# A decoder-trunk step on one Trainium2 core: the first expert pair's down products moved ahead of the second pair's gate and up products, and the third pair's down weights loaded ahead of the fourth pair's gates and ups

## Chip, core and metric

The kernel runs on one NeuronCore of one Trainium2 chip. The metric is the device time of one execution in microseconds (us), as the median of several runs; beside it stands one execution that was taken with the hardware profiler. Engines are named as the profile names them: PE (TensorE), DVE (VectorE), ACT (ScalarE), POOL (GpSimd), SP (SyncE, which here only issues DMAs).

## What is computed

One step of a two-layer decoder trunk (model width 1024) for 256 prompt tokens and 64 sample tokens, 320 in all. Each layer is a mixer (mLSTM with short convolution in layer 0, differential attention in layer 1), then attention over a memory, then a mixture of experts. The change touches the mixture alone:

```python
# per layer: 4 groups of 8 experts; a token takes one group, and two experts in it
for g in range(N_GROUPS):
    h = silu(einsum('nd,edf->nef', x, w_gate[g])) * einsum('nd,edf->nef', x, w_up[g])
    y = y + einsum('nef,efd->nd', h * gate[:, g, :, None], w_down[g])
```

w_gate and w_up of an expert are 1024x256 and w_down is 256x1024, all float32: 1 MiB each, 3 MiB an expert, 96 MiB a layer for 32 experts. Each of them is read once a layer.

## The kernel before, in words

The 32 experts of a layer are worked off as 16 pairs (p or q = 0 to 15). Tokens are sorted by expert into slots, at most 64 slots an expert here (the program has a branch for more, `rounds` = 5; the one that runs has `rounds` = 1, and then `TURN[rounds]` is 12). For a pair q, PE runs `up(q)` (L2368: 64 matmul instructions, gates first, ups second), `weigh` and `select` (L2383, L2392), `combine` of an earlier pair (L2414: adds its rows back to the tokens), `transpose_h(q)` (L2454) and `down(q, half)` twice (L2445: 8 instructions each). ACT and DVE turn the products of `up` into `hg` and copy its transpose into `hT` (`to_hidden`, L2535); `y_high` (ACT, L2531) and `y_low` (DVE, L2585) split the products of `down` into two half-precision parts, from which `combine` reads.

The order on each engine is written out by hand. For q from 1 to 12, `down(q - 1)` stands behind `transpose_h(q)`, so PE has the former pair's down products to run while ACT copies the transpose that `down(q)` and `up(q + 1)` wait for.

The first pairs are special, since the tokens are still being gathered into slots. `gather_first` gives pair 0 its 64-slot tiles; `gather_next` gives the first 256 slots; `gather_rest(k)` (L2345) gives the other 448 slots, one bank of PSUM for each of nine k. Its banks are copied into `xg` by ACT (k even, L2504) and DVE (k odd, L2578). k = 0 and 1 stand ahead of `up(1)`; k = 2 to 8 stand behind `up(1)` and `select(1)`.

POOL copies the tokens of each expert out of `xg` into `xe` (L2636, two copies a pair, two buffers). `up(q)` waits for `xe_ready` of its pair and for `ht_ready` of the former one. The copies for pair 2 wait until all nine parts of `gather_rest` are in `xg`:

```python
            if q == (2 if rounds == 1 else 1):
                pool.wait_ge(S["xg_act"], 11 * l + 11)
                pool.wait_ge(S["xg_dve"], 6 * l + 6)
```

Weights: SP issues all weight loads of the mixture in one queue, in the order in which they stand, each as two DMAs of 1 MiB: gates (into `gu[g % 2, :, 0]`), ups (`gu[g % 2, :, 1]`) and downs (`dws[g % 2]`) of a pair. All three are double buffers, so each load waits for the pair two before it: gates for `gu_half` (the first up instruction of that pair on PE has gone, hence its gate products are done), ups for `gu_used` (`weigh` of that pair), downs for `dw_used` (DVE has got to `y_low(q, 1)` of that pair, L2584). SP waits in order, so a load that waits holds up those behind it. Before the mixture starts, gates, ups and downs of pairs 0 and 1 are loaded without a wait. Behind them stand gates and ups of pair 2, then gates and ups of pair 3, downs of pair 2, gates and ups of pair 4, downs of pair 3, and so on; from p = 12 on the downs of a pair stand ahead of the next pair's gates and ups.

Of the kernel before, what the change touches and what calls it, by code (L numbers as in the profile page):

```python
# [132 lines left out]
def build(nc, a, o):  # L133
# [305 lines left out]
    def _(sp):  # L439
# [70 lines left out]
        for name, n in STREAM:  # L510
            u0 = UNIT[name][0]
            start = 0
            if name == "memk0":
                load_first()
            if name in ("memk0", "memv0"):
                continue
            if name == "qkv":
                load_units(name, 1, 2, MATRIX["qkv_v"])
                load_units(name, 2, 4, MATRIX["qkv_k"])
                start = 4  # L520
            if name in ("memo0", "out_c", "memo1"):
                load_units(name, 0, 1)
            if name == "out_c":
                sp.wait_ge(S["tr_ev"], G_Y)
                sp.dma_start(o["p_k"][0, 0].rearrange("(t p) h m d -> p t (h m d)", p=128), ktok3[:, 0:2, :]
                             ).then_inc(S["out_direct"], 16)
                sp.dma_start(o["s_k"][0].rearrange("b i h m d -> (b i) (h m d)"), ktok3[0:64, 2, :]
                             ).then_inc(S["out_direct"], 16)
                load_keys("d", 2)
                sp.wait_ge(S["out_direct"], 32)  # L530
                sp.wait_ge(S["out_mem"], 96)
                load_values("d", 1)
                load_values("d", 2)
            if name not in ("memo0", "out_c", "memo1"):
                load_units(name, start, n // 2)
            kind = {"memq0": "m0", "memo0": "m0", "qkv": "d", "out_c": "d", "memq1": "m1", "memo1": "m1"}.get(name)
            if name == "memq0":
                sp.wait_ge(S["out_c"], 16 * 10)
                sp.wait_ge(c_out[0], 32)
                sp.wait_ge(c_out[1], 32)  # L540
                sp.wait_ge(S["in_lo"], sum(IN["out_a"]))
                sp.wait_ge(S["out_mem"], 64)
            if name == "qkv":
                sp.wait_ge(gu_used, NPAIR)
                sp.wait_ge(S["small_in"], SMALL)
            if name == "memq1":
                sp.wait_ge(S["bpv_ev"], 2 * NB)
            if name in ("memq0", "qkv", "memq1"):
                load_keys(kind, 0)
                load_keys(kind, 1)  # L550
                load_values(kind, 0)
                if kind != "d":
                    load_values(kind, 1)
                    load_values(kind, 2)
            if name in ("memo0", "out_c", "memo1"):
                for b in range(2, NB):
                    if b > 2 or kind != "d":
                        load_keys(kind, b)
                    if b + 1 < NB:
                        load_values(kind, b + 1)  # L560
                    if b + 1 == NB:
                        load_units(name, 1, 2)
            if name in ("memo0", "memo1"):
                l = int(name[-1])
                sp.wait_ge(S["bpv_ev"], B0[kind] + NB)
                sp.wait_ge(S["ppv_ev"], 4 + 12 * l)
                load_up(l, 0)
                load_up(l, 1)
                load_down(l, 0)
                load_down(l, 1)  # L570
                load_up(l, 2)
                for p in range(2, NPAIR):
                    if p >= TURN[1]:
                        load_down(l, p)
                    if p + 1 < NPAIR:
                        load_up(l, p + 1)
                    if p < TURN[1]:
                        load_down(l, p)
                if l == 0:
                    sp.wait_ge(gu_used, NPAIR - 1)  # L580
                    for s in range(2):
                        load(UNIT["qkv"][0] + s, s, early8(s), MATRIX["qkv_v"](s))
                    sp.wait_ge(dw_used, NPAIR)
                else:
                    final_sp(sp)
# [1702 lines left out]
    def moe_pe(pe, l, rounds):  # L2288
# [46 lines left out]
        def gather_rest(k0, k1):  # L2335
            pe.wait_ge(S["pk_ready"], 4 * l + 4)
            for k in range(k0, k1):
                if k == 0:
                    pe.wait_ge(S["pt_ev"], l + 1)
                if k in (2, 3, 6, 8):  # L2340
                    pe.wait_ge(S["xg_dve"], 6 * l + {2: 1, 3: 2, 6: 3, 8: 4}[k])
                else:
                    pe.wait_ge(S["xg_act"], 11 * l + {0: 3, 1: 4, 4: 6, 5: 7, 7: 8}[k])
                for n, (x, i) in enumerate(PARTS):
                    last = nc.tensor.matmul(ps[:, RBANK[k % 5], 0:SR], x[:, i, k, :], pk[:, i, S1:NSLOT],  # L2345
                                            start=(n == 0), stop=(n == 4))
                last.then_inc(S["xg_ps"], 1)
# [26 lines left out]

        def weigh(q):
            p = q // rounds
            if q >= 2:
                pe.wait_ge(M["y_lo"], 2 * q - (2 if q <= TURN[rounds] else 0))
            if q == 0:
                pe.wait_ge(S["xg_act"], 11 * l + 3)  # L2380
                pe.wait_ge(S["pt_ev"], l + 1)
            for j in range(2):
                last = nc.tensor.matmul(ps[64 * j:64 * j + 64, Y1, T:T + 1], xe[:, q % 2, j, KD, :],  # L2383
                                        ident[:, 2 * p + j:2 * p + j + 1], start=True, stop=True,
                                        skip_group_check=True)
            if q and q % rounds == rounds - 1:
                last.then_inc(gu_used, 1)
# [42 lines left out]
        def down(q, half):  # L2430
            g = NPAIR * l + q // rounds
            if half == 0:
                pe.wait_ge(M["ht_ready"], q + 1)
                if q == 0:
                    pe.wait_ge(S["xg_act"], 11 * l + 6)
                if q % rounds == 0:
                    pe.wait_ge(dw_in[g % 2], 32 * (g // 2 + 1))
                if q:
                    pe.wait_ge(M["y_lo"], 2 * q - 1)
            else:  # L2440
                pe.wait_ge(M["sel_ready"], q + 2 if q < TURN[rounds] else q + 1)
            f = slice(512 * half, 512 * half + 512)
            for kk in range(2):
                for j in range(2):
                    last = nc.tensor.matmul(ps[64 * j:64 * j + 64, (Y0, Y1)[half], :],  # L2445
                                            hT[:, q % 2, 128 * kk + 64 * j:128 * kk + 64 * j + 64],
                                            dws[g % 2][:, j, kk, f], start=(kk == 0), stop=(kk == 1),
                                            skip_group_check=True)
            last.then_inc(M["y_ps"], 1)
# [15 lines left out]
        gather_rest(1, 2)  # L2465
        if rounds > 1:
            gather_rest(2, KD + 1)
        for q in range(1, TURN[rounds] + 1):
            up(q)
            weigh(q)  # L2470
            select(q)
            if q == 2:
                gathered()
                if l == 1:
                    seed()
            if q >= 2:
                combine(q - 2)
            if q == 1 and rounds == 1:
                gather_rest(2, KD + 1)
            transpose_h(q)  # L2480
            down(q - 1, 0)
            down(q - 1, 1)
        q = TURN[rounds]
        combine(q - 1)
        down(q, 0)
# [11 lines left out]
    def moe_act(act, l, rounds):  # L2497
# [31 lines left out]
        def y_high(q, half):  # L2529
            act.wait_ge(M["y_ps"], 2 * q + half + 1)  # L2530
            nc.scalar.copy(yh[:, 512 * half:512 * half + 512], ps[:, (Y0, Y1)[half], :]).then_inc(M["y_hi"], 1)  # L2531
# [11 lines left out]
        rest(0)  # L2543
        if rounds > 1:
            rest(2, 4, 6, 8)
        for q in range(1, TURN[rounds] + 1):
            gate_half(q)
            if rounds == 1 and q == 1:
                rest(2, 4, 6, 8)
            to_hidden(q)  # L2550
            y_high(q - 1, 0)
            y_high(q - 1, 1)
        for q in range(TURN[rounds] + 1, last_step + 1):
            y_high(q - 1, 0)
            y_high(q - 1, 1)
# [7 lines left out]
    def moe_dve(dve, l, rounds):  # L2563
# [40 lines left out]
        rest(1)  # L2604
        if rounds > 1:
            rest(3, 5, 7)
        for q in range(1, TURN[rounds] + 1):
            hidden(q)
            if rounds == 1 and q == 1:
                rest(3, 5, 7)  # L2610
            y_low(q - 1, 0)
            y_low(q - 1, 1)
        for q in range(TURN[rounds] + 1, last_step + 1):
            y_low(q - 1, 0)
            y_low(q - 1, 1)
# [471 lines left out]
```

## Time and profile before

| what | value |
|---|---|
| median of 3 runs | 1279.2 us (1279.09 to 1281.93) |
| the profiled execution: its own time | 1279.12 us |
| its span | 1277.8 us |
| PE busy | 1200.2 us (94% of the span) |
| DVE, ACT, POOL busy | 583.5, 400.0, 146.7 us |
| moved by DMA | 340.65 MB, mean 267 GB/s |
| up products, L2368 | 229.5 us busy, 2048 instructions |
| down products, L2445 | 58.5 us busy twice (two forms), 512 instructions |

PE's share is the mean over stages with different limits. The page's row of GB/s in 40 slices shows two stretches at 420 and above, each about five slices long, one in each layer's mixture; ahead of each lie slices that are far below it (136 and 338 in layer 0, 192 and 319 in layer 1). A share of DMA near 1.00 in a stretch means that the core's 16 DMA engines were moving data all the time.

### The profile page before, as it was taken

What the parts mean: (1) busy time and instruction counts of PE and PEld (TensorE: products, weight loads), DVE (VectorE), ACT (ScalarE), POOL (GpSimd) and SP (SyncE); (2) the same over time, 40 slices, a digit from 0 to 9 for tenths busy, and PEclk for the clock granted to TensorE, in tenths of its full rate; (3) what the DMA queues carried; (4) which work ended last, traced back from release to release, by engine and by line L of the source; (5) the groups of instructions that cost most, each with busy time, mean ns of one, the idle gap of its engine ahead of it and who ended that gap; (6) DMA issues with size and microseconds to landing.
All of it is one profiled execution on the core that took longest, in us unless ns stands there. A gap on an engine that the chain in (4) does not pass through costs nothing.

```text
span 1277.8 us, 22921 instructions
## 1 busy us (share of the span) xinstructions
PE 1200.2 (94%) x9572; PEld 814.5 (64%) x9572; DVE 583.5 (46%) x1163; ACT 400.0 (31%) x739; POOL 146.7 (11%) x184
## 2 busy tenths in 40 slices
PE   6999999999999799999989999989999799999996
PEld 5866679877776555555447776766777466555443
DVE  3764368875545622212145666536554551222222
ACT  3532423263443111111135334455444311111113
POOL 5120013111001011001002230001000101101000
PEclk8999999999999899999999999989999999999999
DMA  9575354468659389999974477703875957999994
GB/s 302 150 235 132 99 167 142 139 224 309 227 193 403 136 338 421 420 421 421 421 291 132 138 260 246 264 1 100 297 274 199 356 192 319 420 420 420 420 420 196
DMA packets 112884, 340.65 MB, mean 267 GB/s; under 512 B 7470, under 2 KB 75386, under 8 KB 84096
## 3 DMA queue, kind: packets, MB, share of 16 engines
q1 hardware_dynamic: 107600, 323.51, 67.1%
q0 software_dynamic: 4736, 14.42, 3.7%
q8 instruction: 79, 1.29, 0.4%
q10 hardware_dynamic: 432, 1.11, 0.3%
q14 instruction: 37, 0.30, 0.1%
HBM read 328.48 MB, written 10.54 MB: 265 GB/s over the span
## 4 chain that ended last, share of the span: by engine, by line
PE 77%; DMA 8%; DVE 6%; ACT 5%; issue 2%; POOL 1%; SPq 0%; DVEq 0%; POOLq 0%; ACTq 0%
PE ps L2368 14%; PE ps L613 9%; PE ps L614 9%; PE ps L615 9%; DMA arena<-in_w_exp_up 8%; PE ps L2445 6%; PE ps L2414 4%; PE ps L1528 3%; PE ps L1542 2%; PE ps L1567 2%; DVE wl L607 2%; PE ps L1631 2%; PE ps L1613 2%; ACT wh L599 1%; PE ps L2345 1%
## 5 line engine op out<-in xcount | busy, mean ns | idle before, releaser
L2368 PE MATMUL ps<-arena,mkv 128*64 128x256 f32 x2048 | 229.5, 381 | 8.8 <-DMA arena<-in_w_exp_up 7.9
L2368 PEld LDWEIGHTS ps<-arena,mkv 128*64 128x64 f32 x2048 | 148.0, 137 | 97.3 <-issue 19.2
L613 PE MATMUL ps<-bx,wh 128*128 128x320 f16 (+2 forms) x688 | 193.4, 288 | 10.1 <-DVE wl L607 4.1
L614 PE MATMUL ps<-bx,wh 128*128 128x320 f16 (+2 forms) x688 | 193.4, 288 | 0.0
L615 PE MATMUL ps<-bx,wl 128*128 128x320 f16 (+2 forms) x688 | 193.2, 288 | 0.0
L607 DVE SCALAR_TENSOR_TENSOR wl<-stg,wh 128x1024 f16<-128x1024 f32 x122 | 154.5, 1306 | 50.1 <-ACT wh L599 50.1
L599 ACT ACTIVATE wh<-stg 128x1024 f16<-128x1024 f32 x122 | 122.3, 1050 | 148.0 <-PE ps L615 130.1
L2585 DVE TENSOR_TENSOR arena<-ps,arena 128x512 f16<-128x512 f32 x64 | 44.0, 688 | 151.1 <-ACT arena L2531 118.0
L613 PEld LDWEIGHTS ps<-bx,wh 128*128 128x128 f16 x688 | 69.1, 101 | 34.3 <-issue 14.4
L2589 DVE COPY arena<-ps 128x1 f32<-128x1 f32 x32 | 5.0, 158 | 187.2 <-PE ps L2392 187.2
L613 PE MATMUL ps<-arena,wh 128*128 128x320 f16 x288 | 87.2, 303 | 0.9 <-ACT mkv L1210 0.9
L614 PE MATMUL ps<-arena,wh 128*128 128x320 f16 x288 | 87.2, 303 | 0.0
L615 PE MATMUL ps<-arena,wl 128*128 128x320 f16 x288 | 87.0, 302 | 0.0
L2636 POOL COPY mkv<-bx 128x576 f32 x60 | 39.9, 668 | 404.2 <-PE ps L2392 290.4
L614 PEld LDWEIGHTS ps<-bx,wh 128*128 128x128 f16 x688 | 67.5, 99 | 21.1 <-issue 1.5
L615 PEld LDWEIGHTS ps<-bx,wl 128*128 128x128 f16 x688 | 67.5, 99 | 20.7
L2527 ACT ACTIVATE mkv<-ps 128x256 f32<-128x256 f32 x32 | 12.3, 384 | 216.5 <-PE ps L2368 216.5
L2414 PE MATMUL ps<-arena,rstd 128*64 128x512 f16 (+1 forms) x360 | 73.9, 381 | 2.8 <-DVE arena L2585 2.8
L2531 ACT CAST arena<-ps 128x512 f16<-128x512 f32 x64 | 37.4, 585 | 94.5 <-PE ps L2445 94.5
L2445 PE MATMUL ps<-stg,mkv 128*64 128x512 f32 x256 | 58.5, 598 | 1.8 <-ACT mkv L2535 1.8
L2445 PE MATMUL ps<-arena,mkv 128*64 128x512 f32 x256 | 58.5, 598 | 0.9 <-ACT mkv L2535 0.9
L1528 PE MATMUL ps<-cst,arena 128*128 128x128 f32 x384 | 52.6, 280 | 3.6 <-ACT arena L1505 2.0
(438 smaller groups left out, 1781.6 us busy)
## 6 DMA issues: line engine op xcount, KB each, us to landing
arena<-in_w_exp_gate SPq DMA_DIRECT2D x64, 1024.0 KB, 15.5
arena<-in_w_exp_up SPq DMA_DIRECT2D x64, 1024.0 KB, 18.0
arena<-in_w_exp_down SPq DMA_DIRECT2D x32, 1024.0 KB, 15.2
stg<-in_w_exp_down SPq DMA_DIRECT2D x32, 1024.0 KB, 16.9
arena<-in_cache_mem_k SPq DMA_DIRECT2D x16, 1024.0 KB, 8.1
arena<-in_cache_mem_v SPq DMA_DIRECT2D x16, 1024.0 KB, 5.4
stg<-in_w_in_a SPq DMA_DIRECT2D x28, 512.0 KB, 4.7
stg<-in_w_qkv_c SPq DMA_DIRECT2D x20, 512.0 KB, 3.9
```

Source lines behind the costliest of these rows:

```text
L599: nc.scalar.mul(wh[:, s, c], src[:, c], WSCALE).then_inc(S["w_hi"], 1)
L607: nc.vector.scalar_tensor_tensor(wl[:, s, c], src[:, c], WSCALE, wh[:, s, c], ALU.mult, ALU.subtract).then_inc(S["w_lo"], 1)
L613: nc.tensor.matmul(out, wh[:, s, at:at + 128], hi, start=start, stop=False, **flags)
L614: nc.tensor.matmul(out, wh[:, s, at:at + 128], lo, start=False, stop=False, **flags)
L615: return nc.tensor.matmul(out, wl[:, s, at:at + 128], hi, start=False, stop=stop, **flags)
L1528: last = nc.tensor.transpose(ps[:, turn_bank(c, b, f), 256 * i + 128 * t:256 * i + 128 * t + 128], kpg[:, b % 2, t, at:at + 128], ident)
L2368: last = nc.tensor.matmul(ps[64 * j:64 * j + 64, UB, 256 * m:256 * m + 256], xe[:, q % 2, j, k, :], gu[:, g % 2, j, m, k, :], start=(k == ...
L2414: nc.tensor.matmul(out, csel[:, q % 3, 128 * i:128 * i + n], y[:, 512 * half:512 * half + 512], start=(first and y is yh), stop=False, ski ...
L2445: last = nc.tensor.matmul(ps[64 * j:64 * j + 64, (Y0, Y1)[half], :], hT[:, q % 2, 128 * kk + 64 * j:128 * kk + 64 * j + 64], dws[g % 2][:, ...
L2531: nc.scalar.copy(yh[:, 512 * half:512 * half + 512], ps[:, (Y0, Y1)[half], :]).then_inc(M["y_hi"], 1)
L2585: V.tensor_tensor(yl[:, f], ps[:, (Y0, Y1)[half], :], yh[:, f], ALU.subtract).then_inc(M["y_lo"], 1)
L2636: nc.gpsimd.tensor_copy(xe[:, q % 2, j], xg[:, :, ds(at, CAP)]).then_inc(M["xe_ready"], 1)
```

## The change

The table of orders changes at four places. PE: `down(0, 0)` and `down(0, 1)` move from behind `transpose_h(1)` to ahead of `up(1)`. ACT and DVE: `y_high(0)` and `y_low(0)` move likewise, ahead of pair 1's work. SP: the downs of pair 2 move ahead of the gates and ups of pair 3. The waits of `weigh` and `down` are set to match (`weigh(1)` now waits until `y_low(0)` is done, since it writes to the bank that `y_low(0, 1)` reads; `down(0, 1)` waits for `sel_ready` of pair 0 alone). No instruction is added or taken away but that one wait. The line numbers behind the first edit are 2 higher than before in what follows.

```diff
                 load_down(l, 0)
                 load_down(l, 1)
                 load_up(l, 2)
-                for p in range(2, NPAIR):
+                load_down(l, 2)
+                load_up(l, 3)
+                for p in range(3, NPAIR):
                     if p >= TURN[1]:
                         load_down(l, p)
...
-            if q >= 2:
-                pe.wait_ge(M["y_lo"], 2 * q - (2 if q <= TURN[rounds] else 0))
+            if q:
+                pe.wait_ge(M["y_lo"], 2 * q - (2 if 1 < q <= TURN[rounds] else 0))
...
-                pe.wait_ge(M["sel_ready"], q + 2 if q < TURN[rounds] else q + 1)
+                pe.wait_ge(M["sel_ready"], q + 2 if 0 < q < TURN[rounds] else q + 1)
...
             gather_rest(2, KD + 1)
+        down(0, 0)
+        down(0, 1)
         for q in range(1, TURN[rounds] + 1):
             up(q)
...
             transpose_h(q)
-            down(q - 1, 0)
-            down(q - 1, 1)
+            if q > 1:
+                down(q - 1, 0)
+                down(q - 1, 1)
...
             rest(2, 4, 6, 8)
+        y_high(0, 0)
+        y_high(0, 1)
         for q in range(1, TURN[rounds] + 1):
...
-            y_high(q - 1, 0)
-            y_high(q - 1, 1)
+            if q > 1:
+                y_high(q - 1, 0)
+                y_high(q - 1, 1)
```

On DVE `y_low` moves as `y_high` does on ACT.

PE at the start of pair 1 in layer 0, first before and then with the change. L2345 (L2347 with the change) is the last part of `gather_rest` ahead of `up(1)`, L2368 (L2370) is `up(1)`, L2383 and L2392 (L2385 and L2394) are `weigh(1)` and `select(1)`.

```order
L2345 MATMUL ps<-arena,wl 128x448
L2345 MATMUL ps<-arena,wh 128x448
L2368 MATMUL ps<-arena,mkv 64x256 x32
L2383 MATMUL ps<-cst,mkv 64x1 x2
L2392 MATMUL ps<-rstd,identb 64x320 x2
```

```order
L2347 MATMUL ps<-arena,wl 128x448
L2347 MATMUL ps<-arena,wh 128x448
L2447 MATMUL ps<-arena,mkv 64x512 x8
L2370 MATMUL ps<-arena,mkv 64x256 x32
L2385 MATMUL ps<-cst,mkv 64x1 x2
L2394 MATMUL ps<-rstd,identb 64x320 x2
```

The down products of pair 0 (L2447) now stand between the gather and `up(1)`. (The order counts a float32 matmul once; the trace shows it as two instructions.)

PE at the end of pair 1, before and with the change. L2454 (L2456) is `transpose_h(1)`, the next L2368 (L2370) is `up(2)`.

```order
L2345 MATMUL ps<-arena,wl 128x448
L2345 MATMUL ps<-arena,wh 128x448
L2454 MATMUL ps<-cst,mkv 128x128 x2
L2445 MATMUL ps<-arena,mkv 64x512 x8
L2368 MATMUL ps<-arena,mkv 64x256 x32
L2383 MATMUL ps<-cst,mkv 64x1 x2
```

```order
L2347 MATMUL ps<-arena,wl 128x448
L2347 MATMUL ps<-arena,wh 128x448
L2456 MATMUL ps<-cst,mkv 128x128 x2
L2370 MATMUL ps<-arena,mkv 64x256 x32
L2385 MATMUL ps<-cst,mkv 64x1 x2
```

Between the transposes of pair 1 and `up(2)` nothing is left.

SP, from the gates of pair 3 on, before and with the change, with the semaphore that each load waits for.

```order
L468 DMA arena<-in_w_exp_gate 128x2048 [waits gu_half]
L468 DMA arena<-in_w_exp_gate 128x2048
L468 DMA arena<-in_w_exp_up 128x2048 [waits gu_used]
L468 DMA arena<-in_w_exp_up 128x2048
L477 DMA arena<-in_w_exp_down 128x2048 [waits dw_used]
L477 DMA arena<-in_w_exp_down 128x2048
L468 DMA arena<-in_w_exp_gate 128x2048 [waits gu_half]
```

```order
L477 DMA arena<-in_w_exp_down 128x2048 [waits dw_used]
L477 DMA arena<-in_w_exp_down 128x2048
L468 DMA arena<-in_w_exp_gate 128x2048 [waits gu_half]
L468 DMA arena<-in_w_exp_gate 128x2048
L468 DMA arena<-in_w_exp_up 128x2048 [waits gu_used]
L468 DMA arena<-in_w_exp_up 128x2048
L468 DMA arena<-in_w_exp_gate 128x2048 [waits gu_half]
```

The downs of pair 2 (L477) now stand ahead of the gates and ups of pair 3; the last row of both is the gates of pair 4, which still wait for `up(2)` on PE.

## Rows read from the trace of the kernel before

**Rows 1.** The page's first line.

```profile
span 1277.8 us, 22921 instructions
```

**Rows 2.** The chain that ended last, in order of time: start, us, what.

```profile
1229.19 25.93 DMA arena<-in_w_exp_up
```

**Rows 3.** Windows: stretch, length, busy PE PEld DVE ACT POOL, PEclk, DMA share, GB/s.

```profile
443.00:448.60 5.60, 5.60 (x53) 3.53 (x52) 0.62 (x1) 0.30 (x1) 0.00 (x0) 1.00 0.07 18
...
459.20:462.90 3.70, 3.70 (x28) 1.82 (x26) 1.38 (x3) 1.17 (x2) 2.15 (x4) 1.00 0.02 9
462.90:650.00 187.10, 181.12 (x1346) 96.88 (x1342) 39.06 (x94) 26.20 (x54) 15.97 (x24) 1.00 1.01 419
1043.40:1048.60 5.20, 5.20 (x48) 3.33 (x48) 0.62 (x1) 0.24 (x1) 0.00 (x0) 1.00 0.04 14
...
1060.00:1063.20 3.20, 3.20 (x26) 1.66 (x24) 1.38 (x3) 1.07 (x2) 1.70 (x3) 1.00 0.01 3
...
1079.00:1081.80 2.80, 2.80 (x24) 1.58 (x22) 1.38 (x3) 0.58 (x1) 0.00 (x0) 1.00 0.06 15
1081.80:1255.00 173.20, 167.52 (x1244) 89.51 (x1240) 36.16 (x87) 24.28 (x50) 14.66 (x22) 1.00 1.01 419
```

**Rows 4.** Timeline of SP's issues, layer 0, pairs 3, 2, 4, 3: start, us, what.

```profile
447.47 0.81 SPq L468 DMA_DIRECT2D arena<-in_w_exp_gate  x2
...
462.00 0.80 SPq L477 DMA_DIRECT2D arena<-in_w_exp_down  x2
465.14 0.80 SPq L468 DMA_DIRECT2D arena<-in_w_exp_gate  x2
468.24 0.80 SPq L468 DMA_DIRECT2D arena<-in_w_exp_up  x2
475.23 0.81 SPq L477 DMA_DIRECT2D stg<-in_w_exp_down  x2
```

**Rows 5.** Timeline, SP's issue of pair 3's downs in layer 1.

```profile
1080.84 0.81 SPq L477 DMA_DIRECT2D stg<-in_w_exp_down  x2
```

**Rows 6.** Timeline, layer 0, pairs 1 and 2: start, us, engine, line, what, [idle before <-releaser].

```profile
442.50 0.37 ACT L2535 COPY mkv<-ps 128x256 f32<-128x256 f32 x1 [2.28 <-PE ps L2454]
...
443.34 7.13 PE L2368 MATMUL ps<-arena,mkv 128*64 128x256 f32 x64
...
457.46 0.53 ACT L2504 COPY bx<-ps 128x448 f32<-128x448 f32 x1 [1.36 <-PE ps L2345]
...
457.58 3.65 PE L2445 MATMUL ps<-arena,mkv 128*64 128x512 f32 x16
457.88 0.38 ACT L2535 COPY mkv<-ps 128x256 f32<-128x256 f32 x1
458.70 2.66 POOL L2636 COPY mkv<-bx 128x576 f32 x4 [16.29 <-ACT bx L2504]
...
461.06 7.08 PE L2368 MATMUL ps<-arena,mkv 128*64 128x256 f32 x64
...
461.92 0.06 DVE L2584 MEMSET arena<- 1x1 f32 x1
```

**Rows 7.** The same place in layer 1.

```profile
1059.04 2.66 POOL L2636 COPY mkv<-bx 128x576 f32 x4 [16.36 <-ACT bx L2504]
...
1061.40 7.08 PE L2368 MATMUL ps<-arena,mkv 128*64 128x256 f32 x64
```

**Rows 8.** The chain elsewhere, where PE waits for POOL: start, us, what.

```profile
895.57 2.15 POOL arena L902
...
897.77 1.34 PE ps L891 x4
```

**Rows 9.** Windows as in rows 3: pauses of PE, and stretches behind them.

```profile
668.00:675.00 7.00, 4.24 (x33) 2.93 (x32) 6.96 (x14) 6.35 (x11) 0.00 (x0) 1.00 0.21 66
...
766.00:771.80 5.80, 2.57 (x29) 2.24 (x32) 5.59 (x12) 3.67 (x6) 1.32 (x2) 1.00 0.59 167
771.80:775.20 3.40, 3.40 (x25) 1.97 (x17) 0.74 (x3) 0.75 (x3) 0.00 (x0) 0.50 0.97 357
```

More of the change, by code:

```diff
@@ L2606, in moe_dve @@
             rest(3, 5, 7)
+        y_low(0, 0)
+        y_low(0, 1)
         for q in range(1, TURN[rounds] + 1):
@@ L2610, in moe_dve @@
                 rest(3, 5, 7)
-            y_low(q - 1, 0)
-            y_low(q - 1, 1)
+            if q > 1:
+                y_low(q - 1, 0)
+                y_low(q - 1, 1)
         for q in range(TURN[rounds] + 1, last_step + 1):
```

## The prediction

> **What bounds the kernel now.** I read the chain first. It ends in layer 1 with a wait of 25.93 us for the last pair's up weights [rows 2]; layer 0's mixture ends in the same way. So the end of each mixture is set by the weight stream, and the question is what sets the stream. The windows answer it: from 462.9 us in layer 0 and from 1081.8 us in layer 1 the DMA engines are busy without a gap (share 1.01, 419 GB/s) until the weights are all there, although PE runs beside them nearly all the time [rows 3]. A load of one pair's gates, ups or downs is two DMAs of 1 MiB, 2.097 MB, and takes 2.097 MB / 419 GB/s = 5.0 us. Whatever moves the start of that gapless stream moves the end of the layer by as much, and what PE gains or loses behind it does not count while the stream lasts.
>
> Ahead of it the stream has holes: 443.0 to 448.6 and 459.2 to 462.9 us in layer 0, and in layer 1 three, 1043.4 to 1048.6, 1060.0 to 1063.2 and 1079.0 to 1081.8 [rows 3]. The timeline of SP's issues says which load ends each: in layer 0 the gates of pair 3 (issued at 447.47 us) and the downs of pair 2 (462.00) [rows 4]; in layer 1 the third hole is ended by the downs of pair 3 (1080.84) [rows 5]. Data moves about 1.0 us behind the issue (447.47 to 448.6; 462.00 to 462.9; 1080.84 to 1081.8).
>
> **What the change costs, part by part.** No product is added. Each load waits for work on PE or DVE, so I move the work first and then the loads.
>
> *Down products of pair 0 ahead of up(1).* Their inputs are there: the transpose of pair 0 is copied by 442.87 us, and PE starts `up(1)` at 443.34 [rows 6]. They take from their start at 457.58 to the next start at 461.06, 3.48 us [rows 6]. So `up(1)` starts at 446.82, and all behind it in pair 1, the gather of parts 2 to 8 included, is 3.48 us later. At the end of pair 1 the down products are no longer there, so PE by itself would be back in time at `up(2)`.
>
> *What is late next.* `up(2)` waits for POOL's copies for pair 2, and these wait for the last part of the gather. Before, that part was copied by ACT at 457.46, POOL copied from 458.70, four copies of 0.665 us in a row, the first two for pair 2: they end at 460.03 [rows 6]. The 3.48 us of down products (457.58 to 461.06) covered this whole chain; PE did not wait. With the change the chain starts 3.48 us later and its cover is gone. Where PE waits for POOL elsewhere, it starts 0.05 us behind POOL's end (895.57 + 2.15 to 897.77) [rows 8]. So `up(2)` starts at 460.03 + 3.48 + 0.05 = 463.56, that is 2.50 us later than before. The other wait, ACT's copy of pair 1's transpose (done at 458.26, then 461.74) [rows 6], is over by then. In layer 1 the same rows lie at the same distance (POOL from 1059.04, `up(2)` at 1061.40) [rows 7], so again 2.5 us: 1059.04 + 1.33 + 3.48 + 0.05 = 1063.90.
>
> *ACT and DVE.* Moving `y_high(0)` and `y_low(0)` ahead costs nothing: both engines are idle beside `up(1)`, which lasts 7.13 us [rows 6]. The new wait of `weigh(1)` for `y_low(0)` is covered by `up(1)` in the same way. Queued behind it on PE are `select(1)` and the gather; nobody waits.
>
> *SP's queue, layer 0.* DVE let go of the down buffer at 461.92, 4.34 us behind the start of the down products (457.58), and SP issued at 462.00 [rows 4, 6]. With the change that is 443.34 + 4.42 = 447.76, with data from 448.76. The gates of pair 3 stand behind them now. They are let go by `up(1)`, at 447.47 + 3.48 = 450.95 [rows 4], so SP is not held up by the downs; the ups follow 3.1 us later, as 468.24 follows 465.14. Three loads run without a gap from 448.76 to 463.76. Then comes the gates' load of pair 4, which waits for `up(2)`: 465.14 + 2.50 = 467.64 [rows 4], data from 468.64. Before, its data started when the downs of pair 2 were through, 463.0 + 5.0 = 468.0. So the hole is only moved: the downs fill none of it that counts, and the gates of pair 4 are 0.6 us later. One load further on: before, the downs of pair 3 (issued 475.23) waited for the queue until 478.0; now they are issued at 477.73, data from 478.73. The stream is 0.7 us later for good. From there on the order of loads is the old one. **Layer 0: +0.7 us.**
>
> *SP's queue, layer 1.* There the last hole is ended by the downs of pair 3, which are let go by pair 2's work on PE, not by the queue [rows 3, 5]. All of that lies behind `up(2)`: 1080.84 + 2.5 = 1083.3. **Layer 1: +2.5 us.**
>
> *The sum.* 0.7 + 2.5 = 3.2 us. The span of 1277.8 us [rows 1] becomes 1281.0, the profiled execution's time of 1279.12 us 1282.3. That execution lies 0.1 us below the median, 1279.2, so the forecast is **1282.4 us**, 0.25% slower. The bounds of the one uncertain term, the delay d of `up(2)`: not under 0.73 us (ACT's copy of the transpose, 458.26 + 0.05 against 457.58), not much over 2.9 (POOL's spans are rough; 0.4 us on two copies). Over that range layer 0 gives d - 1.8 and layer 1 gives d, together -0.3 to +4.0. I take 2.5, since POOL's start has a row in each layer and its copies the same 0.665 us.
>
> The load rate is a row too: 419 GB/s while the stream is gapless [rows 3]. The Trainium skill's page "DMA: Bandwidth & Descriptors", section "Bandwidth", gives a core about 358 GB/s from its memory, an estimate by which a load would take 5.9 us, the gates of pair 4 in layer 0 would be bound by the queue both before and after, and the sum would be 2.3 us instead of 3.2. The trace disagrees with that figure here, and I keep the row.
>
> **The rivals.**
> 1. *The fill works.* If `up(2)` started no later than before (GpSimd's records being rough, or its copies being early), the gates of pair 4 in layer 0 would be issued at 465.14 with their data from 466.14 instead of 468.0: 1.9 us gained, nothing in layer 1, whose last hole hangs on PE. That is 1277.3 us, not slower, and it would decide from a delay under 0.9 us (d - 1.8 + d below 0). For it: the first hole in layer 0 is 5.6 us long and the downs do fit into it. Against it: POOL's start stands 1.1 us behind the transposes in both layers [rows 6, 7], and its wait for the whole gather is written in the code. No row offers a gain over 0.3%: all that could come back in layer 0 is the 1.9 us.
> 2. *ACT's copy is the late one.* With d = 0.73 the sum is -0.3 us, 1278.9 us. It needs POOL to be done by 458.26 us, before the trace has it start [rows 6].
> 3. *The clock.* PE now pauses for about 2.4 us ahead of `up(2)` in each layer. A pause of 2.76 us (between 668 and 675) left the granted clock at 1.00, the 2.4 GHz level; two pauses close together in 766.0 to 771.8, 3.2 us in all, were followed by 3.4 us at 0.50, which is 1.2 GHz [rows 9]. Such a spell within `up(2)` costs half its length, 1.7 us, on the path to the next load: 3.2 + 1.7 in one layer, 3.2 + 3.4 in both, 1284.1 to 1285.8 us. It decides from whether the clock falls in the pause. The Trainium skill's page "TensorE: Matmul & The Clock Gate", Part 1, states that a TensorE without work falls back to the lower clock and that activity gives it back; it speaks against any change that adds a pause, and the rows above bear it out for one pattern and not for the other.
> 4. *The change doesn't do what it says.* The order shows that it does; I give this no chance.
>
> **How the numbers follow.** Forecast (POOL's copies late, clock kept) 0.65: 1281.6 to 1283.2 with the bounds of d from 2.1 to 2.9. The clock 0.17: 1284.1 to 1285.8. Rival 2 0.07: 1278.9. Rival 1 0.06: 1277.3. The last 0.05 is for a gain that no row shows, under 1275.4. A measurement of this kernel can tell about 0.3%, 3.8 us, from no change: 1275.4 to 1283.0. Over 1283.0 lies the clock's 0.17 and some 0.14 of the forecast's own case: slower 0.31. Faster 0.05. Same 0.64. The range takes in rival 2 and the clock and leaves out rival 1, the last case and longer spells at the lower clock: 1278.6 to 1285.8.
>
> **What would show it right or wrong.** In the profile after: `up(2)` with an idle time of some 2.4 us ahead of it, ended by POOL's copy, in both layers; SP's issue of pair 2's downs near 447.8 us and of pair 4's gates near 467.6; a gapless stream in layer 0 from about 448.8 to 463.8, a hole of some 5 us, then no hole until the end; in layer 1 the downs of pair 3 issued near 1083.3 plus layer 0's shift; the last wait for up weights still there, some 3 us later. An `up(2)` without a wait, a second hole under 3 us in layer 0, or a granted clock of 0.50 behind the pause would show me wrong in step, and the time would go to rival 1 or 3.

## The result, and the profile after

The changed kernel takes 1284.73 us (median of 6 runs, 1278.86 to 1285.76), the kernel before 1279.14 us beside it (6 runs, 1278.42 to 1281.93). The ratio is 1.0040 with a 95% interval of 1.0021 to 1.0059: slower by 5.6 us, where 3.2 us were forecast. The profiled execution is the longest of the six, 1285.76 us.

The page's first line, which answers to [rows 1], 6.6 us more:

```profile
span 1284.4 us, 22921 instructions
```

The place first. Timeline of the changed kernel, layer 0, pairs 1 and 2, and the same place in layer 1 (start, us, engine, line, what, idle before and what ended it), to be read beside [rows 6, 7]; the lines' numbers have moved by 2 to 11.

```profile
442.92 3.65 PE L2447 MATMUL ps<-arena,mkv 128*64 128x512 f32 x16
446.40 7.08 PE L2370 MATMUL ps<-arena,mkv 128*64 128x256 f32 x64
...
460.89 0.38 ACT L2540 COPY mkv<-ps 128x256 f32<-128x256 f32 x1
461.71 2.67 POOL L2647 COPY mkv<-bx 128x576 f32 x4 [19.63 <-ACT bx L2509]
463.10 8.81 PE L2370 MATMUL ps<-arena,mkv 128*64 128x256 f32 x64 [2.44 <-POOL mkv L2647]
...
1064.90 2.66 POOL L2647 COPY mkv<-bx 128x576 f32 x4 [19.80 <-ACT bx L2509]
1066.28 8.81 PE L2370 MATMUL ps<-arena,mkv 128*64 128x256 f32 x64 [2.44 <-POOL mkv L2647]
```

The down products of pair 0 now stand ahead of `up(1)`, and PE waits 2.44 us for POOL's copies ahead of `up(2)`, in both layers. `up(2)` starts 463.10 - 442.92 = 20.18 us behind the start of the down products; before, it started 461.06 - 443.34 = 17.72 us behind the start of `up(1)` [rows 6]: 2.46 us later. And then it takes 8.81 instead of 7.08 us, 1.73 us more for the same 64 products. The windows say why (stretch, length, busy PE, PEld, DVE, ACT, POOL, PEclk, DMA share, GB/s):

```profile
448.30:463.90 15.60, 13.16 (x95) 7.65 (x93) 3.40 (x7) 2.79 (x6) 2.18 (x4) 0.98 0.98 401
464.00:469.70 5.70, 5.70 (x44) 3.60 (x42) 0.00 (x0) 0.00 (x0) 0.38 (x1) 0.77 0.02 7
469.70:650.00 180.30, 175.38 (x1296) 93.49 (x1294) 38.57 (x94) 26.25 (x54) 15.96 (x24) 1.00 1.01 418
...
462.70:466.20 3.50, 3.10 (x16) 1.83 (x18) 0.00 (x0) 0.00 (x0) 1.67 (x3) 0.57 0.33 138
466.20:469.00 2.80, 2.80 (x28) 1.82 (x26) 0.00 (x0) 0.00 (x0) 0.00 (x0) 0.93 0.00 0
...
1067.00:1072.90 5.90, 5.90 (x42) 3.65 (x40) 0.00 (x0) 0.00 (x0) 0.56 (x1) 0.71 0.05 15
1083.20:1088.40 5.20, 5.20 (x34) 2.33 (x34) 1.38 (x3) 1.49 (x3) 0.00 (x0) 1.00 0.07 30
1088.40:1260.00 171.60, 166.54 (x1242) 89.26 (x1238) 36.19 (x87) 24.33 (x50) 14.64 (x22) 1.00 1.01 419
```

From 462.7 to 466.2 us, behind the pause, the granted clock is 0.57: most of the stretch lies at 1.2 GHz, and PE gets through 16 products where the next 2.8 us at 0.93 hold 28. The stream's rows answer to [rows 3]: the downs do fill the first hole, three loads run from 448.3 to 463.9, and then there is a hole of 5.7 us instead of 3.7. In layer 1 the last hole, 5.2 us, ends at 1088.4 instead of 1081.8.

SP's issues, layer 0 (pair 2's downs, pair 3's gates, pair 4's gates, pair 3's downs), then pair 3's downs in layer 1, beside [rows 4, 5]:

```profile
447.34 0.80 SPq L477 DMA_DIRECT2D arena<-in_w_exp_down  x2
450.48 0.81 SPq L468 DMA_DIRECT2D arena<-in_w_exp_gate  x2
...
468.91 0.81 SPq L468 DMA_DIRECT2D arena<-in_w_exp_gate  x2
...
479.00 0.81 SPq L477 DMA_DIRECT2D stg<-in_w_exp_down  x2
...
1087.46 0.81 SPq L477 DMA_DIRECT2D stg<-in_w_exp_down  x2
```

The chain's last wait in each layer, first of before, then of after (start, us, what; the second row of before is in [rows 2]):

```profile
625.23 25.85 DMA arena<-in_w_exp_up
```

```profile
627.43 26.08 DMA arena<-in_w_exp_up
...
1235.78 25.97 DMA arena<-in_w_exp_up
```

The last up weights of layer 0 land at 651.08 us before and at 653.51 after, those of layer 1 at 1255.12 and 1261.75. To compare kernels whose mixtures don't begin at the same time, I take the stretch from the start of PE's first product here (`up(1)` before, the downs of pair 0 after; in layer 1 at 1043.67 and 1046.11) to that landing, by the timeline and the chain of each profiled execution:

| kernel | layer 0, us | against before | layer 1, us | against before | both | `up(2)` later by, layer 0 |
|---|---|---|---|---|---|---|
| before | 207.74 | | 211.45 | | | |
| after | 210.59 | +2.85 | 215.64 | +4.19 | +7.0 | 2.46 |
| again | 210.60 | +2.86 | 215.78 | +4.33 | +7.2 | 2.46 |
| e1_pe_part | 211.22 | +3.48 | 215.71 | +4.26 | +7.7 | 2.46 |
| e3_fill | 209.30 | +1.56 | 214.02 | +2.57 | +4.1 | 2.46 |
| e4_split | 208.64 | +0.90 | 213.07 | +1.62 | +2.5 | 1.38 |
| e5_early | 207.20 | -0.54 | 212.29 | +0.84 | +0.3 | 0.74 |

A single execution gives each row, and rows two and three, the same kernel, differ by 0.15 us. The spans add what happens elsewhere: in after, layer 0's stretch begins 0.42 us earlier than before, and the way from one mixture to the next is as long as before (392.6 us), so 7.0 us in the mixtures are 6.6 us in the span. How far a single stretch can be trusted shows in layer 0 of e1_pe_part: it is 0.6 us over after and again, though pair 4's gates are issued at the same distance from its start (468.53 - 442.53 = 26.00 us, in after 468.91 - 442.92 = 25.99).

The medians are 5.6 us over before here and 5.3 us in again, between the 4.1 us of e3_fill, which kept its clock, and the 7.0 to 7.2 us with a spell at the lower clock in both layers. The profiled executions of after, again and e1_pe_part are each the longest of their runs, and where the other runs had such spells is not recorded; that the run at the median has both is not shown.

### The profile page after: what moved, and what is told of

Read it like the earlier page. It is cut to its first block, busy times and chain, and to the rows that moved or that the text cites. A ratio compares the mean times of both kernels' runs of the same rounds, so it can differ in the third digit from the quotient of the medians.

```text
span 1284.4 us, 22921 instructions
## 1 busy us (share of the span) xinstructions
PE 1201.8 (94%) x9572; PEld 816.5 (64%) x9572; DVE 583.8 (45%) x1163; ACT 400.4 (31%) x739; POOL 146.7 (11%) x184
## 3 DMA queue, kind: packets, MB, share of 16 engines
q8 instruction: 79, 1.29, 0.4%
## 4 chain that ended last, share of the span: by engine, by line
PE 77%; DMA 8%; DVE 6%; ACT 5%; issue 2%; POOL 2%; POOLq 0%; SPq 0%; DVEq 0%; ACTq 0%
PE ps L2370 14%; PE ps L615 9%; PE ps L617 9%; PE ps L616 9%; DMA arena<-in_w_exp_up 8%; PE ps L2447 6%; PE ps L2416 4%; PE ps L1530 3%; PE ps L1544 2%; PE ps L1569 2%; DVE wl L609 2%; PE ps L1633 2%; PE ps L1615 2%; ACT wh L601 1%; PE ps L2347 1%
## 5 line engine op out<-in xcount | busy, mean ns | idle before, releaser
L2370 PE MATMUL ps<-arena,mkv 128*64 128x256 f32 x2048 | 231.9, 384 | 12.8 <-DMA arena<-in_w_exp_up 6.7
L2370 PEld LDWEIGHTS ps<-arena,mkv 128*64 128x64 f32 x2048 | 150.0, 139 | 101.4 <-issue 20.9
L2447 PE MATMUL ps<-stg,mkv 128*64 128x512 f32 x256 | 58.5, 598 | 1.8 <-ACT mkv L2540 1.8
L2447 PE MATMUL ps<-arena,mkv 128*64 128x512 f32 x256 | 58.5, 598 | 0.9 <-ACT mkv L2540 0.9
```

Of the source, the lines that this page charges most:

```text
L2370: last = nc.tensor.matmul(ps[64 * j:64 * j + 64, UB, 256 * m:256 * m + 256], xe[:, q % 2, j, k, :], gu[:, g % 2, j, m, k, :], start=(k == ...
```

## The experiments

**The changed kernel once more** (again), without an edit, to have a second trace of the pauses.

> The changed kernel as it is, once more, beside the next three on one chip. Theory: 5 to 6 us slower than before, made of 3.2 us (pair 2's up products wait for POOL's copies, 2.5 us in each layer) and of spells of the lower TensorE clock that follow PE's new pause of 2.4 us in each layer (up to 1.7 us each, in most runs but not all). Rival (chance): the 5.6 us was the spread of the first runs; then 3.2 us or less.

Measured: 1284.0 us (6 runs, 1281.4 to 1286.41) against 1278.74 of before (27 runs), ratio 1.0034 (1.0022 to 1.0046). Windows behind the two pauses:

```profile
463.30:467.00 3.70, 3.54 (x18) 2.05 (x20) 0.00 (x0) 0.00 (x0) 1.43 (x3) 0.54 0.27 113
1066.70:1071.00 4.30, 4.20 (x24) 2.58 (x26) 0.00 (x0) 0.00 (x0) 1.38 (x3) 0.62 0.23 93
```

The lower clock is back in both layers: it was no chance of one execution.

**Filling the pause** (e3_fill): POOL stays late, but PE has something to do. 11 products that nobody reads stand between pair 1's transposes and `up(2)`.

```diff
+        def fill(n):
+            for _ in range(n):
+                nc.tensor.matmul(ps[:, Y0, 0:SR], xnh[:, 0, 0, :], pk[:, 0, S1:NSLOT], start=True, stop=True)
...
             if q > 1:
                 down(q - 1, 0)
                 down(q - 1, 1)
+            elif rounds == 1:
+                fill(11)
```

> The changed kernel, with 11 matmuls of the gather's shape (448 columns, into a free bank, their results unused) between the first transposes of pair 1 and pair 2's up products. They fill some 2.1 us of PE's pause of 2.4 us. Theory: pair 2's up products still start when POOL is done, so the 3.2 us stay; the granted clock stays at 1.00 behind them, so the clock's share goes: 1282.3 us against 1279.1 before. Rival (the lower clock has another cause than the pause, or costs nothing): no different from the changed kernel, 1284.7.

Measured: 1281.69 us (10 runs, 1279.03 to 1284.66), ratio 1.0025 (1.0014 to 1.0037), 3.0 us over before. Timeline of this kernel, layer 0, with `up(2)` of layer 1 as its last row, and the window of layer 0's `up(2)`:

```profile
460.40 2.24 PE L2462 MATMUL ps<-arena,wh 128*128 128x448 f16 x11
461.62 2.66 POOL L2654 COPY mkv<-bx 128x576 f32 x4 [19.72 <-ACT bx L2516]
463.00 7.13 PE L2370 MATMUL ps<-arena,mkv 128*64 128x256 f32 x64 [0.35 <-POOL mkv L2654]
...
1061.30 7.13 PE L2370 MATMUL ps<-arena,mkv 128*64 128x256 f32 x64 [0.37 <-POOL mkv L2654]
```

```profile
463.00:470.20 7.20, 7.20 (x72) 4.87 (x74) 0.00 (x0) 0.03 (x1) 1.28 (x2) 1.00 0.39 131
```

`up(2)` starts as late as in the changed kernel, 463.00 - 442.82 = 20.18 us behind the downs, still on POOL. But the clock is 1.00, and it takes 7.13 us; in layer 1 too, where it stands with 0.37 us of idle time ahead of it. So it is PE's pause that brings the lower clock here, and not the late start. By the table the stretches are 2.9 us (again: 3.1) shorter than those of the changed kernel. By the medians it is 2.3 us, with intervals of the two ratios that overlap: the trace carries this verdict more than the times do.

This kernel is also the forecast's own case, POOL late and clock kept, in the run itself. Layer 1's stretch is 2.57 us longer where 2.5 was said; layer 0's 1.56 where 0.7 was said. The stream behind layer 0's hole, the first two rows from e3_fill and the third, for the same two microseconds, from before:

```profile
478.00:480.00 2.00, 2.00 (x22) 1.35 (x20) 0.00 (x0) 0.00 (x0) 0.00 (x0) 1.00 0.80 307
480.00:650.00 170.00, 164.67 (x1220) 87.64 (x1218) 36.19 (x87) 24.28 (x50) 14.64 (x22) 1.00 1.01 421
...
478.00:480.00 2.00, 2.00 (x22) 1.35 (x20) 0.00 (x0) 0.00 (x0) 0.00 (x0) 1.00 0.98 393
```

The downs of pair 3 reach the queue when it runs empty: 307 instead of 393 GB/s over 2 us is 0.4 us lost at 421 GB/s, which I had taken as nothing.

**A shorter pause** (e4_split): POOL copies the first seven of nine parts for pair 2 before the last part of the gather is there, and the other two behind it.

```diff
-            if q == (2 if rounds == 1 else 1):
+            if q == 1 and rounds > 1:
                 pool.wait_ge(S["xg_act"], 11 * l + 11)
                 pool.wait_ge(S["xg_dve"], 6 * l + 6)
             if q >= 2:
                 pool.wait_ge(M["sel_ps"], q - 1)
+            if q == 2 and rounds == 1:
+                pool.wait_ge(S["xg_act"], 11 * l + 10)
+                pool.wait_ge(S["xg_dve"], 6 * l + 5)
+                ats = [offset(pool, 4 + j) for j in range(2)]
+                for j in range(2):
+                    nc.gpsimd.tensor_copy(xe[:, 0, j, 0:7], xg[:, 0:7, ds(ats[j], CAP)])
+                pool.wait_ge(S["xg_act"], 11 * l + 11)
+                pool.wait_ge(S["xg_dve"], 6 * l + 6)
+                for j in range(2):
+                    nc.gpsimd.tensor_copy(xe[:, 0, j, 7:KD + 1], xg[:, 7:KD + 1, ds(ats[j], CAP)]
+                                          ).then_inc(M["xe_ready"], 1)
+                continue
```

> The changed kernel, with POOL's copies for pair 2 in two parts: parts 0 to 6 of each expert's tokens as soon as those are gathered, parts 7 and 8 behind the last copies. Same work, POOL done about 1.1 us earlier. Theory: pair 2's up products start 1.1 us earlier, PE's pause is 1.3 us and the clock stays: layer 0 -0.4, layer 1 +1.4, together +1.0, 1280.1 us. Rival (the down products or the order of loads themselves cost the time, POOL is only the last of several waits): 1284 us or more.

Measured: 1280.79 us (11 runs, 1278.37 to 1285.07), ratio 1.0014 (1.0002 to 1.0026), 2.0 us over before. Timeline, layer 0 (its second row holds the first 36 of `up(2)`'s 64 products), and the window of `up(2)`:

```profile
465.51 0.53 POOL L2654 COPY mkv<-bx 128x128 f32 x2
466.10 4.11 PE L2370 MATMUL ps<-arena,mkv 128*64 128x256 f32 x36 [1.36 <-POOL mkv L2654]
```

```profile
466.10:473.20 7.10, 7.10 (x70) 4.76 (x72) 0.00 (x0) 0.00 (x0) 1.30 (x2) 1.00 0.49 189
```

The pause is 1.36 instead of 2.44 us, the clock stays at 1.00 behind it in both layers, and `up(2)` is 1.38 us later than before. The interval, 0.3 to 3.3 us, holds the expected 1.0 and leaves out the rival's 1284 us. By the table layer 0 is 0.90 us longer where 0.4 us shorter was said, and layer 1 1.62 us longer where 1.4 was said: as in e3_fill, layer 0's term is the one that was too small.

**POOL not late at all** (e5_early): pair 2's tokens come from the first 128 slots, which are there early; the wait for the rest of the gather moves to pair 3.

```diff
-            if q == (2 if rounds == 1 else 1):
+            if q == (3 if rounds == 1 else 1):
                 pool.wait_ge(S["xg_act"], 11 * l + 11)
                 pool.wait_ge(S["xg_dve"], 6 * l + 6)
             if q >= 2:
                 pool.wait_ge(M["sel_ps"], q - 1)
+            if q == 2 and rounds == 1:
+                for j in range(2):
+                    nc.gpsimd.tensor_copy(xe[:, 0, j], xg[:, :, CAP * j:CAP * j + CAP]).then_inc(M["xe_ready"], 1)
+                continue
```

> The changed kernel, with pair 2's tokens copied from the first 128 slots instead of the pair's own, so that POOL need not wait for the rest of the gather (pair 2's products are then made of other tokens; all other work is the same). Theory: pair 2's up products wait for ACT's copy of pair 1's transpose alone, 0.7 us behind the transposes; no pause that matters, no fall of the clock: layer 0 -1.1, layer 1 +0.7, 1278.8 us, no different from before. Rival (the earlier down loads really fill the hole once POOL is out of the way): 1277 us or less. Rival (the loss is the loads' order): 1282 us or more.

Measured: 1278.81 us (11 runs, 1275.87 to 1279.61) against 1278.74, ratio 0.9999 (0.9989 to 1.0008). Timeline of PE, and SP's issue of pair 4's gates:

```profile
461.04 7.13 PE L2370 MATMUL ps<-arena,mkv 128*64 128x256 f32 x64 [0.72 <-issue]
```

```profile
465.14 0.81 SPq L468 DMA_DIRECT2D arena<-in_w_exp_gate  x2
```

With POOL early `up(2)` is still 461.04 - 442.58 - 17.72 = 0.74 us later than before. That is rival 2's delay, 0.73 us, with its price of about nothing. Both rivals lie outside the interval, 1277.3 to 1279.8 us. So the loss of the changed kernel comes through POOL's late copies, to within that interval, and the new order of products and loads gains nothing that shows even where POOL is not in its way.

**The two halves of the change.** First the moved products alone (e1_pe_part), with SP's old order of loads; against the changed kernel:

```diff
-                load_down(l, 2)
-                load_up(l, 3)
-                for p in range(3, NPAIR):
+                for p in range(2, NPAIR):
```

> The moves on PE, ACT and DVE alone; SP's queue as before (gates and ups of pair 3 ahead of the downs of pair 2). Theory (the loss comes from pair 2's up products, which wait for POOL, and the order of these three loads is worth nothing, since all three are through before pair 4's gates are let go): the same as the changed kernel, 1284 us, with the gates of pair 4 issued at the same place, some 4 us later than before, and PE's pause of 2.4 us there. Rival (the loads' order is what costs): no different from before, 1279 us.

Measured: 1285.17 us (4 runs, 1282.08 to 1286.19) against 1278.84 of before (15 runs), ratio 1.0042 (1.0026 to 1.0058). SP's issues in this kernel, layer 0 (pair 3's gates and ups, pair 2's downs, pair 4's gates), and the window behind the pause:

```profile
450.09 0.81 SPq L468 DMA_DIRECT2D arena<-in_w_exp_gate  x2
453.19 0.80 SPq L468 DMA_DIRECT2D arena<-in_w_exp_up  x2
454.04 0.99 SPq L477 DMA_DIRECT2D arena<-in_w_exp_down  x2
...
468.53 0.81 SPq L468 DMA_DIRECT2D arena<-in_w_exp_gate  x2
```

```profile
462.70:466.20 3.50, 3.49 (x18) 2.14 (x20) 0.00 (x0) 0.00 (x0) 1.31 (x2) 0.54 0.99 414
```

By the medians it loses as much as the whole change: whether the downs' load stands ahead of or behind pair 3's gates and ups makes no measured difference, since the three loads are through before pair 4's gates are let go either way. And a third execution has the lower clock behind the pause, in both layers (layer 1's stretch in the table).

Then the loads alone (e2_sp_part), with the products in the old order:

```diff
                 load_up(l, 2)
-                for p in range(2, NPAIR):
+                load_down(l, 2)
+                load_up(l, 3)
+                for p in range(3, NPAIR):
```

> The move in SP's queue alone; PE, ACT and DVE as before. The downs of pair 2 are let go at 462.0 us, and the gates and ups of pair 3 now stand behind them. Theory (the stream's start decides): in layer 0 the gapless stream starts at 463 with two more loads to move, +10 us; in layer 1 the five loads from 1063.2 on end at 1088.3 instead of pair 3's downs starting at 1081.8, +6.5 us; 1295.5 us. Rival (SP's order matters little, as PE's work is the bound there): under 1285 us.

Measured: 1294.87 us (4 runs, 1292.87 to 1295.99), ratio 1.0129 (1.0113 to 1.0144), 16.0 us over before. SP's issues, layer 0:

```profile
461.95 0.81 SPq L477 DMA_DIRECT2D arena<-in_w_exp_down  x2
462.80 1.15 SPq L468 DMA_DIRECT2D arena<-in_w_exp_gate  x2
...
465.08 0.89 SPq L468 DMA_DIRECT2D arena<-in_w_exp_gate  x2
```

The last wait of layer 0 in this kernel's chain:

```profile
635.57 25.65 DMA arena<-in_w_exp_up
```

Layer 0's stretch, from `up(1)` at 443.28 to 661.22, is 217.94 us, 10.2 us over before where 10 was said; in layer 1 the way from `up(1)` (1050.83) to the end of the span (1291.6) is 6.6 us longer where 6.5 was said. Both terms of the theory hold.

SP waits for the down buffer until 461.95, and pair 3's gates, which were free to go at 447.47 [rows 4], stand behind it for 15 us. The two halves are no sum: the second is harmless only because the first lets the down buffer go early.

**A version that beats both** (v1_seed), from the same reading and on the kernel before: if the last hole of layer 1 hangs on PE's work ahead of it, work that is not needed there should go. The `seed()` of layer 1 (48 products, 5.3 us of PE; the expectation's 60 is too many) moves from pair 2 to the end of the loop, where the weight stream had been the bound.

```diff
-                                         start=(j == 0), stop=False, skip_group_check=True)
+                                         start=False, stop=False, skip_group_check=True)
...
-            first = q == 0 and l == 0
+            first = q == 0
...
                 gathered()
-                if l == 1:
-                    seed()
...
         q = TURN[rounds]
+        if l == 1:
+            seed()
         combine(q - 1)
```

> The kernel before, with the 60 matmuls of layer 1 that put the residual into the banks (seed, 5 us on PE between pair 2's up and pair 1's down products) moved to pair 12, behind pair 11's down products, where PE waits 1.4 us for DVE; the sums start from the first combine instead. Theory: the third hole of layer 1 (2.8 us, ended by the downs of pair 3) goes, since those are let go 5 us earlier, and the gapless stream starts at 1063.2; the end moves by 3.5 us at most, as PE's own work behind it has 3.4 us of waits for weights to give: 1275.8 us. Rival (PE is the bound as soon as the stream ends earlier): 1277.5 us or more.

Measured: 1276.15 us (11 runs, 1274.36 to 1280.28), ratio 0.9984 (0.9974 to 0.9994): 2.7 us under before. SP's issue of pair 3's downs in layer 1, the window of the stream, and two rows of the chain:

```profile
1073.31 0.81 SPq L477 DMA_DIRECT2D stg<-in_w_exp_down  x2
```

```profile
1061.80:1250.00 188.20, 184.45 (x1382) 101.50 (x1380) 39.10 (x94) 26.26 (x54) 15.98 (x24) 1.00 1.01 420
```

```profile
1172.51 25.97 DMA arena<-in_w_exp_up
...
1208.51 4.95 PE ps L2403 x45
```

The third hole of layer 1 [rows 3] is gone; the stream runs without a gap from 1061.8. Pair 3's downs are issued 1073.31 - 1041.42 = 31.9 us behind `up(1)`, before 1080.84 - 1043.67 = 37.2. But the last wait for weights in the chain now ends at 1198.5, and from there on PE is the bound, the moved `seed()` with it: that is where the rest of the gain ends, by the mechanism that the rival named.

## Why the prediction was right in its path and wrong in its size

*The bound.* Right. The streams' ends move, by the table, and so does the span; from 469.7 and from 1088.4 us on the DMA engines are busy without a gap at 418 and 419 GB/s, and the last wait of each layer is still that for the up weights.

*What is late next.* Right. `up(2)` waits for POOL, by 2.44 us, in both layers, and its start moves by 2.46 us where 2.50 was said. e5_early shows that the loss hangs on those copies, and gives rival 2's lesser bound of 0.73 as 0.74 us.

*ACT and DVE.* Right: `weigh(1)` starts 453.31 - 446.40 = 6.91 us behind `up(1)`, before 450.30 - 443.34 = 6.96, so the new wait costs PE nothing.

*SP's queue.* Its issues came as forecast. Pair 2's downs were put at 447.8 and came at 447.34, with all of this place 0.42 us early. Pair 4's gates were put at 467.6 and came at 468.91: 467.64 - 0.42 + 1.73 of the clock is 468.95. The downs of pair 3 in layer 1 were put 2.5 us later, apart from what layer 0 does; 1087.46 - 1046.11 against 1080.84 - 1043.67 is 4.18 later, 2.5 and the clock's 1.7.

*Layer 0's term.* Too small. 0.7 us was said, and 1.56 us measured where the clock was kept (e3_fill). Some 0.4 us of the difference is the gap ahead of pair 3's downs, which the working left out; the other 0.4 us has no row of its own and, with stretches that can differ by 0.6 us, stays open. *Layer 1's term*, 2.5 us, measured 2.57.

*The alternative with 358 GB/s* is a slip in one place: with loads of 5.9 us three loads from 448.76 end at 466.5, ahead of the data of pair 4's gates at 468.64, so only the kernel before would be bound by the queue there (468.9); the 2.3 us follow all the same. Nor does the trace speak against the figure: the Trainium skill's page "DMA: Bandwidth & Descriptors", section "Bandwidth", gives it for two cores that stream from the same memory, and this kernel runs on one.

*The step that failed* is the choice between the forecast and rival 3: "the clock kept" had 0.65, the clock 0.17, and so the sum had nothing for it. A clock at the lower level behind the pause is the sign that the prediction itself had named. It fell behind this pause in both layers of all three executions profiled (after, again, e1_pe_part): `up(2)` takes 1.73 us more each time, and by the table the stretches of after are 1.29 and 1.62 us longer than those of e3_fill, 2.9 us together. So the forecast's 0.7 + 2.5 + 0 is 1.56 + 2.57 + 2.9 in these executions. That rival 3's end for both layers, 1285.8, is within 1.1 us of the median of 1284.7 is in part luck: it had layer 0 too small and the clock's price, 3.4 us, too large, and the median need not have both spells. The median also lies in the range of 1278.6 to 1285.8 only because the range took in this rival; the forecast's own case ended at 1283.2.

I had weighed one pause of 2.76 us that left the clock alone against two close together that did not [rows 9], and took the single pause for the likelier pattern. The later traces show that this was one execution's evidence: the same stretch that kept its clock before has a spell in others (last section). The Trainium skill's page "TensorE: Matmul & The Clock Gate", Part 1, by which a TensorE without work falls back to the lower clock and activity gives it back, was the warning; the rows behind the pause (0.57 and 0.54) agree with it, and so does the filled pause with 1.00.

*Rival 1*, a gain from the filled hole, is out: e5_early, which comes nearest to its case (`up(2)` 0.74 us late, where the rival allows 0.9), measures 0.9999, and e1_pe_part shows that the new order of loads adds nothing measurable to the moved products.

## What to carry to other kernels

Work that stands between a producer and its user is often the cover of a chain on other engines: before it is moved, list what ran beside it, and see what is waited for once it is gone (here 3.48 us of down products covered POOL's copies). A pause that is put into TensorE's stream should be priced with the lower clock behind it, in the forecast and not beside it, when the stretch behind it is on the path; products that nobody reads can keep the clock where the pause can't be avoided. Where a stream of loads without gaps sets the end, look for what holds back its start: moving 5 us of products from there to where the stream was the bound gained 2.7 us, where neither new order of the loads tried here gained anything.

## What the runs showed of the hardware

Whether a pause is followed by the lower clock changes from run to run at the same place in the program. Between 668 and 675 us before kept 1.00 [rows 9]; e3_fill, whose program is the same there but for the times, has its clock down from 671.3 to 674.7, and has no spell from 771.8 to 775.2, where before had one [rows 9]:

```profile
671.30:674.70 3.40, 2.65 (x11) 1.49 (x12) 3.40 (x9) 3.40 (x7) 0.00 (x0) 0.56 0.01 2
771.80:775.20 3.40, 2.08 (x25) 1.36 (x25) 2.15 (x6) 1.29 (x2) 0.00 (x0) 1.00 0.79 241
```

Each of the nine executions profiled has the first pause, of 2.75 or 2.76 us. Behind it the clock falls in four (the mean over 671 to 678 us is 0.76 in e1_pe_part and e3_fill and 0.80 in again; e4_split, where the pause ends at 675.56, has 0.55 from 678 to 680) and not in the other five. At the second place it is the other way round: those five have a spell (a mean of 0.76 over the 7 us around it) and those four have none (1.00). So a pause's length alone does not decide it; what does was not tried. Of the pauses ahead of `up(2)`, those of 2.44 us were followed by a spell in six of six, those of 1.36 us (e4_split) in none of two, those of some 0.4 and 0.7 us (e3_fill, e5_early) in none of four. What pauses between 1.36 and 2.44 us would do there was not tried, and how often the spells came among the unprofiled runs is not known. The changed kernel's quickest run, 1278.86 us, has a mean granted clock of 0.987, the five others 0.977 to 0.981; but the mean does not tell where a spell lies, and the runs of the kernel before have 0.977 to 0.986 as well.

These spells also set how far one execution can be compared with another. The profiled execution of e3_fill has the span of before, 1277.8 us, though its two mixtures are 4.1 us longer: its way from the last landing of layer 0 (652.12) to the first load of layer 1 (979.93) takes 327.8 us at a mean clock of 0.99, before 331.5 (651.08 to 982.58) at 0.97. Differences of a few microseconds were read from stretches, not from spans.
